# Token norms turned in quarter pieces over four banks, and shorter orders behind the router and at both ends

## The diff under test

A turned tile goes in four pieces of 256 columns into banks 2 to 5, which both tiles share, so the second tile's turns wait for the first tile's low parts. Turns, additions and halves of the second weight unit are put in other orders on every engine; unit 1 of layer 1 gets buffers of its own (v1_hi, v1_lo). In the router VectorE has one copy less and the mask is made ahead of the difference of the top two. At the start the second token tile is loaded ahead of the gains, and the first cast is made in halves. At the end the squares are summed in four, with the two halves added and scaled on VectorE and not on GpSimd.

```diff
+        def first_bank(s, t):
+            return t if s else 1 - t
...
-            sp.dma_start(h[:, 0, :], x[0:P, :]).then_inc(h_in[0], 16)
+            for t in range(NT):
+                sp.dma_start(h[:, t, :], x[P * t:P * t + P, :]).then_inc(h_in[t], 16)
             sp.dma_start(gain[:, :], gains[:, :]).then_inc(gain_in, 16)
-            sp.dma_start(h[:, 1, :], x[P:S, :]).then_inc(h_in[1], 16)
...
+                    if n == DEPTH * NNORM:
+                        gp.wait_ge(final_sum, t + 1)
+                    else:
+                        link(gp.tensor_scalar(ss[:, c], ss[:, c], 1.0 / width, EPS, ALU.mult, ALU.add))
...
-            def half_hi(s, t, q):
-                act.wait_ge(u_turned, 4 * s + 2 * t + q + 1)
-                act.activation(u_hi[:, 4 * q:4 * q + 4, P * t:P * t + P],
-                               ps[:, 2 + 2 * t + q, :].rearrange("p (k c) -> p k c", k=4), ACT.Copy).then_inc(u_hi_out, 1)
+            def piece_hi(s, t, r):
+                act.wait_ge(u_turned, 8 * s + 4 * t + r + 1)
+                act.activation(u_hi[:, 2 * r:2 * r + 2, P * t:P * t + P],
+                               ps[:, 2 + r, 0:S].rearrange("p (k c) -> p k c", k=2),
+                               ACT.Copy).then_inc(u_hi_out, 1)
...
@@ ACT, layer 1 @@
                     for t in range(NT):
                         act.wait_ge(h_ffn, 2 * t + 2)
-                        act.wait_ge(u_turned, 2 * t + 2)
+                        act.wait_ge(u_turned, 4 * t + 4)
                         square(l * NNORM + N_MIX, t)
-                        if t == 0:
-                            feed(LAYER1 + 1)
-                        for q in range(2):
-                            half_hi(1, t, q)
+                        for r in range(4):
+                            piece_hi(1, t, r)
...
                     feed(LAYER1)
+                    second_unit(l, LAYER1, v1_hi)
...
@@ ACT, expert stage @@
-                    gathered(1, 0, FIRST_BANKS[0])
+                    for b in range(2):
+                        gathered(b + 1, b, FIRST_BANKS[b])
...
@@ ACT, end @@
-            for t in range(NT):
-                act.wait_ge(last_sc, 3 + t)
-                act.activation(junk[:, D * t:D * t + D].rearrange("p (a b) -> p a b", a=2), ps[:, LAST_BANKS[t], :],
-                               ACT.Square, accum_out=ss[:, 4 * i + t:4 * i + t + 1]).then_inc(sumsq, 1)
+            for a in range(2):
+                for t in range(NT):
+                    act.wait_ge(last_sc, 2 * a + t + 1)
+                    c = 4 * i + 2 * t + a
+                    act.activation(junk[:, D * t + 512 * a:D * t + 512 * a + 512], ps[:, LAST_BANKS[t], :][:, a, :],
+                                   ACT.Square, accum_out=ss[:, c:c + 1]).then_inc(sumsq, 1)
...
+            def piece_lo(s, t, r):
+                dve.wait_ge(u_hi_out, 8 * s + 4 * t + r + 1)
                 c = slice(P * t, P * t + P)
...
-            def second_unit(first):
+            def second_unit(first, hi, lo, half):
                 dve.wait_ge(hi_made, first + 2)
-                dve.tensor_tensor(out=up0_lo[:, :], in0=raw_at(first + 1), in1=up0_hi[:, :].bitcast(F32),
-                                  op=ALU.subtract).then_inc(lo_made, 1)
+                c = slice(UNIT // 2 * half, UNIT // 2 * half + UNIT // 2)
+                dve.tensor_tensor(out=lo[:, c], in0=raw_at(first + 1)[:, c], in1=hi[:, c].bitcast(F32),
+                                  op=ALU.subtract).then_inc(lo_made if half else first_lo, 1)
...
@@ DVE, start @@
-                    dve.tensor_copy(whi[:, 0, :], raw_at(0)).then_inc(first_hi, 1)
+                    for half in range(2):
+                        c = slice(1024 * half, 1024 * half + 1024)
+                        dve.tensor_copy(whi[:, 0, c], raw_at(0)[:, c]).then_inc(first_hi, 1)
...
@@ DVE, layer 1 @@
                     add_ffn(0, 1)
+                    second_unit(LAYER1, v1_hi, v1_lo, 0)
                     dve.wait_ge(frow_in, 16)
                     tokens(l * NNORM + N_MIX, 0, frow)
                     add_ffn(1, 0)
-                    half_lo(1, 0, 0)
+                    piece_lo(1, 0, 0)
+                    piece_lo(1, 0, 1)
                     add_ffn(1, 1)
-                    half_lo(1, 0, 1)
-                    feed(LAYER1 + 1)
+                    piece_lo(1, 0, 2)
+                    piece_lo(1, 0, 3)
+                    second_unit(LAYER1, v1_hi, v1_lo, 1)
                     tokens(l * NNORM + N_MIX, 1, frow)
-                    half_lo(1, 1, 0)
-                    half_lo(1, 1, 1)
+                    for r in range(4):
+                        piece_lo(1, 1, r)
...
@@ DVE, layer 0's feed-forward @@
-                    second_unit(FFN0)
-                    add_xo(0, 1)
+                    second_unit(FFN0, up0_hi, up0_lo, 0)
                     dve.wait_ge(grow_in, 16)
                     tokens(N_FFN, 0, grow)
+                    add_xo(0, 1)
+                    piece_lo(0, 0, 0)
+                    piece_lo(0, 0, 1)
                     add_xo(1, 1)
-                    half_lo(0, 0, 0)
+                    piece_lo(0, 0, 2)
+                    piece_lo(0, 0, 3)
+                    second_unit(FFN0, up0_hi, up0_lo, 1)
                     tokens(N_FFN, 1, grow)
...
@@ DVE, expert stage @@
-            second_unit(MOE0)
-            add_xo(0, 1)
+            second_unit(MOE0, up0_hi, up0_lo, 0)
             dve.wait_ge(grow_in, 32)
             tokens(i, 0, grow)
+            add_xo(0, 1)
             add_xo(1, 1)
-            half_lo(2, 0, 0)
+            for r in range(4):
+                piece_lo(2, 0, r)
             tokens(i, 1, grow)
-            for t, q in ((0, 1), (1, 0), (1, 1)):
-                half_lo(2, t, q)
+            second_unit(MOE0, up0_hi, up0_lo, 1)
+            for r in range(4):
+                piece_lo(2, 1, r)
...
@@ DVE, router @@
-            link(dve.tensor_tensor(out=rt1[:, 3, :], in0=rt1[:, 1, :], in1=rt1[:, 0, :], op=ALU.subtract))
             dve.tensor_tensor(out=mask, in0=one0, in1=one1, op=ALU.add).then_inc(r_mask, 1)
+            dve.tensor_tensor(out=rt1[:, 3, :], in0=rt1[:, 1, :], in1=rt1[:, 0, :], op=ALU.subtract).then_inc(r_mask, 1)
...
@@ DVE, end @@
+            for t in range(NT):
+                dve.wait_ge(sumsq, sums_before(i) + 3 + t)
+                c = 4 * i + 2 * t
+                link(dve.tensor_tensor(out=ss[:, c:c + 1], in0=ss[:, c:c + 1], in1=ss[:, c + 1:c + 2], op=ALU.add))
+                dve.tensor_scalar(ss[:, 4 * i + t:4 * i + t + 1], ss[:, c:c + 1], 1.0 / D, EPS, ALU.mult,
+                                  ALU.add).then_inc(final_sum, 1)
...
@@ PE @@
+                if t:
+                    pe.wait_ge(u_lo_out, 8 * s + 4)
+                for k in range(KD):
+                    ins = pe.transpose(ps[:, 2 + k // 2, P * (k % 2):P * (k % 2) + P], xn[:, t, P * k:P * k + P],
+                                       ident[:, :])
+                    if k % 2:
+                        ins.then_inc(u_turned, 1)
...
@@ PE, layer 1 @@
                     turn_tokens(1, 0)
-                    v_of_tile(l, 0, range(KD)).then_inc(half_pair, 1)
+                    v_of_tile(l, 0, range(7))
                     pe.wait_ge(h_ffn, 4)
                     turn_tokens(1, 1)
+                    v_of_tile(l, 0, range(7, KD)).then_inc(half_pair, 1)
...
@@ PE, output projection of cross attention and layer 0's feed-forward @@
+                            if l == 0 and j == part == 1 and k == 3:
+                                pe.wait_ge(xp_out, XH * (l + 1))
+                                turn_tokens(0, 0)
...
-                    pe.wait_ge(xp_out, XH * (l + 1))
-                    turn_tokens(0, 0)
-                    pe.wait_ge(out_read_dve, sum(o[0] == 0 and o[1] in BY_DVE for o in OUTS))
-                    every_token(0, FFN0, 0, range(4))
+                    pe.wait_ge(out_read_dve, sum(o[0] == 0 and o[1] in BY_DVE for o in OUTS) - 1)
+                    every_token(0, FFN0, 0, range(7))
                     turn_tokens(0, 1)
-                    every_token(0, FFN0, 0, range(4, 8)).then_inc(gu_ps, 1)
+                    every_token(0, FFN0, 0, range(7, 8)).then_inc(gu_ps, 1)
...
@@ PE, expert stage @@
             turn_tokens(2, 0)
-            pe.wait_ge(out_read_dve, out_reader(OUT_NO[DEPTH - 1, "xo", 1, 1])[1])
-            every_token(2, MOE0, 0, range(4))
+            pe.wait_ge(out_read_dve, out_reader(OUT_NO[DEPTH - 1, "xo", 0, 1])[1])
+            every_token(2, MOE0, 0, range(5))
             turn_tokens(2, 1)
-            every_token(2, MOE0, 0, range(4, 6))
+            every_token(2, MOE0, 0, range(5, 7))
```

More of the change, by code:

```diff
@@ L188, in trunk @@
         up0_lo = sb("up0_lo", [P, UNIT], F32R, over="sbw")
+        v1_hi = sb("v1_hi", [P, UNIT], F32R, over="gb")
+        v1_lo = sb("v1_lo", [P, UNIT], F32R, over="xtok")
         wdt = sb("wdt", [P, KD * 16])
@@ L557, in square, with second_unit @@
```

(66 more changed lines are left out.)

47 lines of the change are left out of this document (20 added, 27 removed).

## The program it belongs to

```python
for i in range(DEPTH):                       # DEPTH = 2
    u = rmsnorm(h, norm_mix[i])
    proj = u @ w_in[i]                       # z | xBC | dt | q k v | two gates
    y_ssd = ssd_branch(...)                  # conv, chunked scan, SiLU gate, group norm
    y_sb = stick_breaking_attention(qkv)
    merged = sigmoid(g_ssd) * (y_ssd @ w_ssd_o[i]) + sigmoid(g_sb) * (y_sb @ w_sb_o[i])
    h = h + merged @ w_out[i]
    h = h + cross_attention(rmsnorm(h, norm_xa[i]), rmsnorm(mem, norm_mem[i]), ...)
    u = rmsnorm(h, norm_ffn[i])
    if i % 2 == 0:
        h = h + (silu(u @ w_gate) * (u @ w_up)) @ w_down          # D_FF = 2816
    else:
        h = h + moe_ffn(u, ...)              # router, top 2 of 8 SwiGLU experts
return rmsnorm(h, final_norm)
```

## Baseline

| what | value |
|---|---|
| median of 3 runs | 1574.72 us (1574.49 to 1574.77) |
| the profiled execution's own time | 1574.1 us |
| its span | 1572.0 us |
| TensorE (PE) busy | 1541.6 us, 98% |
| VectorE (DVE) busy | 1221.6 us, 78% |
| ScalarE (ACT) busy | 993.7 us, 63% |
| mean of one wlo subtraction, 128x2048, line 1054 | 2394 ns |
| second token tile's load at the start: issue, and what the chain shows of its landing | 1.72, 5.22 us |
| first transpose of the kernel, first product | 7.95, 11.49 |
| first and last scatter product of the end, last start | 1562.26, 1564.29 |
| TensorE's wait in front of the router's products | 0.3 us |

### Its profile

One profiled execution on the slowest core, in us unless ns is written; L12 is line 12 of the kernel. 1 busy time (PEld: TensorE's weight loads), 2 busy tenths in 40 slices (PEclk: granted clock), 3 DMA queues, 4 the chain that ended last, 5 costly groups with the idle time before them and its releaser, 6 DMA issues.

```text
span 1572.0 us, 22208 instructions
## 1 busy us (share of the span) xinstructions
PE 1541.6 (98%) x8060; PEld 1304.0 (83%) x8060; DVE 1221.6 (78%) x1123; ACT 993.7 (63%) x1022; POOL 82.2 (5%) x82
## 2 busy tenths in 40 slices
PE   7999999999999999999999999999999999999998
PEld 7978889788888978889788888888888888888886
DVE  5696775566565697675788998989989899898986
ACT  5574645555444564645577777777767777777774
POOL 3021100000000112100000000000000000000000
PEclk9999999999999999999999999999999999999999
DMA  7335454454554334555479999999989999989993
GB/s 274 135 117 184 181 188 143 181 189 186 192 187 164 124 110 174 193 195 189 161 290 371 358 362 331 339 376 357 367 338 344 365 364 366 332 339 375 357 371 133
DMA packets 57239, 404.99 MB, mean 258 GB/s; under 512 B 6848, under 2 KB 6976, under 8 KB 8656
## 3 DMA queue, kind: packets, MB, share of 16 engines
q1 hardware_dynamic: 56016, 399.77, 68.2%
q0 software_dynamic: 1152, 4.26, 0.8%
HBM read 402.96 MB, written 1.05 MB: 257 GB/s over the span
## 4 chain that ended last, share of the span: by engine, by line
PE 90%; DVE 5%; ACT 3%; issue 1%; DMA 0%; DVEq 0%; SPq 0%; POOL 0%; ACTq 0%
PE ps L1686 25%; PE ps L1688 25%; PE ps L1687 25%; PE ps L1693 5%; PE ps L1697 2%; DVE wlo L1054 2%; PE ps L2283 1%; PE ps L1767 1%; PE ps L1974 1%; ACT whi L960 1%; ACT whi L513 1%; DVE xc L1224 1%; DVE wlo L1585 0%; PE ps L1783 0%; PE ps L1878 0%
## 5 line engine op out<-in xcount | busy, mean ns | idle before, releaser
L1585 DVE TENSOR_TENSOR wlo<-raw_e,whi 128x2048 fp32r<-128x2048 f32 x261 | 597.5, 2292 | 73.9 <-ACT whi L960 66.1
L960 ACT ACTIVATE whi<-raw_e 128x2048 fp32r<-128x2048 f32 x261 | 499.2, 1914 | 55.9 <-PE ps L1688 43.4
L1054 DVE TENSOR_TENSOR wlo<-raw,whi 128x2048 fp32r<-128x2048 f32 x113 | 270.1, 2394 | 106.9 <-ACT whi L513 106.9
L1686 PE MATMUL ps<-whi,xn_r 128*128 128x512 f32 x696 | 278.4, 400 | 0.6 <-issue 0.6
L1688 PE MATMUL ps<-wlo,xn_r 128*128 128x512 f32 x696 | 272.2, 391 | 0.0
L1687 PE MATMUL ps<-whi,o_both 128*128 128x512 f32 x696 | 271.3, 390 | 0.0
L513 ACT ACTIVATE whi<-raw 128x2048 fp32r<-128x2048 f32 x113 | 216.2, 1914 | 65.4 <-PE ps L1688 64.6
L1686 PE MATMUL ps<-whi,hT_hi 128*128 128x512 f32 x440 | 172.7, 393 | 0.8 <-DVE wlo L1585 0.8
L1688 PE MATMUL ps<-wlo,hT_hi 128*128 128x512 f32 x440 | 171.3, 389 | 0.0
L1687 PE MATMUL ps<-whi,hT_lo 128*128 128x512 f32 x440 | 171.3, 389 | 0.0
L1688 PEld LDWEIGHTS ps<-wlo,xn_r 128*128 128x128 f32 x696 | 130.6, 188 | 28.0
(11 more groups left out here) (338 smaller groups left out, 2313.9 us busy)
## 6 DMA issues: line engine op xcount, KB each, us to landing
raw_e<-units SPq DMA_DIRECT2D x264, 1024.0 KB, 6.9
raw<-units SPq DMA_DIRECT2D x115, 1024.0 KB, 4.8
xtok<-mem POOLq DMA_DIRECT2D x2, 1024.0 KB, 5.4
xc<-gain_rows POOLq DMA_DIRECT2D x4, 512.0 KB, 6.7
h<-x SPq DMA_DIRECT2D x2, 512.0 KB, 4.4
out<-xn SPq DMA_DIRECT2D x1, 512.0 KB, 2.6
out<-xn SPq DMA_DIRECT2D x2, 256.0 KB, 2.6
wdt<-w_dt SPq DMA_DIRECT2D x1, 64.0 KB, 5.0
```

The costliest lines, as they stand in the source:

```text
L960: act.activation(whi[:, (MOE0 + j) % HL, :], raw_e[:, (RAW + j) % RAW_E, :], ACT.Copy).then_inc(hi_made, 1)
L1054: dve.tensor_tensor(out=wlo[:, u % HL, :], in0=raw_at(u), in1=whi[:, u % HL, :].bitcast(F32), op=ALU.subtract).then_inc(lo_made, 1)
L1585: dve.tensor_tensor(out=wlo[:, (MOE0 + j) % HL, :], in0=raw_e[:, (RAW + j) % RAW_E, :], in1=whi[:, (MOE0 + j) % HL, :].bitcast(F32), op=AL ...
L1686: pe.matmul(o, a_hi, b_hi, start=start, stop=False)
```

## Forecast, written ahead of the run

The prediction took TensorE, busy 98% of the span, as the bound, with only its holes and the ends counting. Its terms -1.7 - 1.0 - 0.8 - 0.4 summed to -3.9, so 1570.8 us, between 1568.9 and 1572.5.

## Measured

Change in run time: -0.39%.

The changed kernel takes 1568.37 us (median of 6 runs, 1567.83 to 1568.76), the kernel before 1574.47 us (6 runs): a ratio of 0.9961 with a 95% interval of 0.9951 to 0.9972, or 6.1 us less. The forecast was 1570.8 us, 3.9 us less, with a range of 1568.9 to 1572.5: the way was right, the size too small, and the time lies just under the range. The profiled execution's own time was 1567.83 us, its span 1566.1 us, 5.9 less than before. Of the six runs of the kernel with the order of the gathered banks put back, further down, one took 1911.06 us at a granted clock of 0.75 and is left out of its median.

A forecast was written before the change was run, and what follows sets the result against it.

The forecast's parts named there:

- the holes it named behind the turns: Ahead of two feed-forward stages and layer 1: four TensorE waits of 4.3 us in all, each 1.07 us after the turns.
- layer 1: Both turns' holes shrink by 0.8 each, unit 1's 0.30 wait goes, 0.1 is lost to a tighter second turn: -1.7 us.
- layer 0's feed-forward: Turns go ahead of the output projection's last products, the 1.07 hole goes, the normalised tile is in time: -1.0 us.
- the expert stage: Turns stay behind the products and their hole shrinks: -0.8 us; the experts then keep TensorE's pace.
- TensorE's holes alone bound the time: Whole kernel: TensorE is busy 98% of the span, so only its short holes and the two ends count.
- The wait for the low part of unit 1: Layer 1: the wait of 0.30 us goes, since that low part comes in halves.
- the wait of 0.3 in front of the router's products: Expert stage, ahead of the router: this TensorE wait of 0.3 us stays.
- The router's saved steps: Router: the saved steps lie behind TensorE's products, so they give 0.
- The start: Kernel start: second token tile comes about 0.4 us earlier and the first cast is halved: -0.4 us.
- the end: Kernel end: squares cut in four, but VectorE gets two more small steps a tile and its scaling starts no earlier: 0.
- The other side: Rival at the six turns: shared banks and reordered VectorE queue open new waits, gain lost: 1575.5 us; no separate chance given.

## Looking back

### Why the forecast had the right way and too small a size

The main cause of the 6.1 us is the size of the piece that goes between a turn (the eight transposes of a tile of 128 tokens) and its first product. A tile is turned on TensorE, copied to a high part on ScalarE and subtracted to a low part on VectorE. With 256 columns in a piece and not 512, the first product starts 1.40 us after the first transpose, and not 2.10. With the two engines working on 512 columns again, and all else left as changed, the kernel took 1572.6 us, 4.2 us more than the changed kernel's 1568.37; I estimate that some 0.7 of that is owed to instructions that reach over two banks (a wait of 1.20 and not 1.07, at five places), so that the size is worth about 3.5 of the 6.1 us in the changed kernel's places. All the rest of the change, without the smaller piece, gave 1.8 us (1572.6 against 1574.44). The rest of the change works on top of this: one product behind a turn hides what the quarter leaves (with that cover taken from two turns the kernel took 1569.31 us, and the first product behind each came 0.5 us later in the trace), and halves of the second unit's low part let the scaled tile be there in time (with the low part whole it took 1569.24, and TensorE waited 0.40 and 0.54 us for the tile). These losses overlap, so they are not to be summed.

What failed in the forecast of 3.9 us less is the size of three terms; the holes it named behind the turns were there, and closed or shrank as it said. The terms are layer 1 (second turn too small), layer 0's feed-forward (the hole read too small, and small gaps not looked for) and the expert stage, where a hole ahead of the first expert product stood at nothing, without a reason. These three measured 2.54, 1.49 and about 1.5 us by start times, against 1.7, 1.0 and 0.8.

**TensorE's holes alone bound the time.** Right. Its busy time went from 1541.6 to 1540.4 us, its waits for the low parts of turned tiles from 4.3 us to 0.7, and the gain of the first 790 us (6.03) stayed until the last product (5.87): the experts kept TensorE's pace.

**Layer 1, forecast -1.7, measured -2.54 (0.70, 0.50 and 1.34).** The mechanism was right at both turns. The first turn was sized well (0.8 against 0.70). The step that failed is the second turn: the forecast took the same 0.8 there, though one product of three passes, 0.69 us, stands behind it. A quarter leaves TensorE idle for about 0.53 us from the last transpose on (with two covers removed each such turn gave 0.37 in the list of waits, 0.54 by the starts), so the product covers all of it and the whole old hole goes, 1.23 us by the starts; the other 0.11 of the 1.34 is that the product behind the wait for unit 1 had held the next one back, 0.34 us between the two starts and not 0.23. The wait for the low part of unit 1 was worth 0.50 and not 0.30, and the forecast had its cause wrong: not the halves closed it, since with that low part in one piece the wait stayed away, but that it is made ahead of the turn, in a buffer of its own (at 476.09 in that kernel, at 484.12 before the change).

**Why the list of waits reads low.** The old hole of 1.07 us was 1.23 by the starts: 1.34 from the last transpose's start to the product's, where transposes in a row start 0.11 apart. The row of a transpose shows 0.27 us and so runs into the hole. The Trainium skill, in the page "Perfetto Trace Analysis", in its part on the tensor engine's instruction, says that the profiler estimates the end of a TensorE instruction from its size, and that its time is therefore a model; these starts agree with it. By this each hole of that list that was closed altogether was worth about 0.15 us more than the forecast gave it; one that only shrank, from 1.07 to 0.37, gave the 0.70 that the list says.

**Layer 0's feed-forward, forecast -1.0, measured -1.49 (1.26 and 0.23).** Right in mechanism: the turn went inside the output projection, the scaled tile was ready at 292.36 and the turn began at 292.71. The size was off by the same 0.15, by the rounding of 1.07 to 1.0, and by 0.23 from there to the second turn, which the kernel before lost in small gaps that the forecast did not look for: the first product behind the hole held the next back (0.31 us between their starts, not 0.23), and the second turn began 0.32 and not 0.23 behind the product ahead of it.

**Expert stage, forecast -0.8, measured about -1.5.** The turn gave 0.70, near the forecast 0.8. What the sum did not have is a hole of 0.64 us in the list (0.78 by the starts) between the gather and the first expert product. It stood in the list before the change as a wait for "issue", and the forecast passed over that name. It was a true wait: the second gathered bank was copied only behind the rounding of the activations. With that order alone put back the wait was there again, 0.62, and the kernel took 1568.78 us. Another step was wrong and changed nothing in the sum: the wait of 0.3 in front of the router's products was to stay, and it went.

**The router's saved steps, forecast 0.** Half right. With the wait in front of the router's products gone TensorE was 5.63 us ahead behind them, but it began the rank products (the next that need something of the router, its mask) only 5.25 us earlier, with a new wait of 0.2 for the mask, so nothing was gained on the way. But with the copy and the old order of mask and difference put back (and the start and the end with them) TensorE waited 0.6 us for the mask and not 0.2, and the kernel took 1569.23 us: the saved steps kept 0.4 us from being lost on top. They were worth nothing against the old timing and 0.4 against the new one.

**The start, forecast -0.4, and the end, forecast 0.** The trace shows 0.33 at the start, but with the old order of loads and the whole first cast the start was just as early (the first dt product at 17.91 against 17.88), and with the start as changed it came as late as 18.10 in one trace, so the forecast's cause is not confirmed. The second token tile was squared from 6.96 in the kernel before, and from 5.82 with the old order and 5.80 with the new one in the changed kernel; whether that load lands late by the order or by chance stays open, with one trace of each kernel. The end is 7.69 us behind the last product's start, 7.73 before: 0, as forecast, since VectorE's two more steps a tile take back what the shorter squares give: its scaling began 2.09 us behind the last product's start (1566.38) and begins 2.07 behind it now (1560.49).

**The other side.** The forecast's rival was that new waits at the turns give the gain back. None came there; the one new wait, 0.2 for the mask, is the router's. The halves of the low part have a share in this. With the low part whole, GpSimd's step beside it took 0.92 us and TensorE waited 0.40 and 0.54 us. The Trainium skill, in "GPSIMD Engine Reference", in "Key points", says that GpSimd shares its SBUF interfaces with VectorE and contends with VectorE instructions that have two SBUF inputs; the low part is such an instruction, and the trace agrees: 0.19 us without it, 0.92 beside it.

### What to carry to other kernels

Where a tensor engine waits for a chain of copy and subtraction behind its own turns, cut the first piece first, and then put just one product behind the turn, if it is as long as what the piece leaves; the two together close the whole hole, and the cover is worth only what the piece has left. Read such a hole by the starts of the instructions around it, and take waits named "issue" as seriously as those with a name. When a bound engine is freed by microseconds, look again at chains that had no slack to lose: here a router's mask that nothing waited for before costs 0.2 us after, and would have cost 0.6 with the old steps.

### What the runs showed of the hardware that was not expected

A copy and a subtraction of 512 columns over two banks left TensorE waiting 1.20 us; those of 512 columns in one bank left it 1.07. Half of it lies in front of the copy, which began 0.70 us after the first transpose over two banks (480.68 to 481.38) and 0.63 in one (481.06 to 481.69), and half behind it: the subtraction began 0.70 us after the copy's start over two banks (481.38 to 482.08), and 0.63 in one (481.69 to 482.32). The copies themselves took the same (two in 1.09 and 1.08 us).

GpSimd's single-column step took 0.19 us alone, 0.51 to 0.58 beside a VectorE subtraction of 128x1024 with both inputs in SBUF, and 0.91 to 1.58 beside one of 128x2048. What these have in common is the end: wherever such a subtraction was running when the step began, 16 times in the seven traces, the step's record ended 0.05 us behind the subtraction's, however late it had begun (291.43 behind 291.38 and 486.46 behind 486.41 in the kernel before, 483.26 behind 483.22 in the changed one). In all 16 the end of the subtraction beside it set when the step was done.
